# A weight ring of 14 places, teams of five, a gate stage in pairs and one store in a two-layer streaming kernel

**Profiler page.** How to read it: one execution, slowest core, us unless ns; L and a number is a source line. 1 busy time by engine, 2 the same in 40 slices (tenths; PEclk the granted TensorE clock), 3 DMA queues, 4 the chain that set the end, 5 groups by cost and what they waited for, 6 DMA issues and landing times.

```text
span 479.6 us, 11128 instructions; the slowest of 8 cores (468.0 to 479.6 us)
## 1 busy us (share of the span) xinstructions
PE 449.0 (94%) x4638; PEld 383.5 (80%) x4638; DVE 229.7 (48%) x648; ACT 151.9 (32%) x388; POOL 84.1 (18%) x220
## 2 busy tenths in 40 slices
PE   7999999999999999999999999999999997889790
PEld 7885588866779999999999999997755685669650
DVE  1836899977622345555553001464333656440331
ACT  4432435234542332222222113574403223230020
POOL 3030075401001312222221101251010111110000
PEclk9999999998999999999999999999999999989986
DMA  8999327408946999887775999834999999999608
GB/s 223 318 319 323 94 74 256 157 1 277 310 161 176 322 336 284 260 253 245 232 241 179 284 302 338 271 131 140 310 316 293 335 337 330 332 327 333 222 12 19
DMA packets 22505, 115.96 MB, mean 242 GB/s; under 512 B 5924, under 2 KB 6804, under 8 KB 11574
## 3 DMA queue, kind: packets, MB, share of 16 engines
q1 hardware_dynamic: 21814, 113.74, 76.1%
q0 software_dynamic: 496, 1.46, 0.8%
q10 hardware_dynamic: 144, 0.03, 0.0%
HBM read 113.42 MB, written 1.81 MB: 240 GB/s over the span
## 4 chain that ended last, share of the span: by engine, by line
PE 75%; DMA 10%; DVE 7%; ACT 2%; issue 2%; SPq 1%; DVEq 0%
PE psum L1011 28%; PE psum L1018 16%; PE psum L1126 9%; DMA ring<-in_weights 8%; PE psum L713 3%; PE psum L741 2%; DMA xk<-in_xk 2%; DVE bias_s L1581 2%; PE psum L737 2%; PE psum L882 1%; PE psum L732 1%; PE psum L843 1%; PE psum L802 1%; DVE score_m L1572 1%; PE psum L874 1%
## 5 line engine op out<-in xcount | busy, mean ns | idle before, releaser
L1011 PE MATMUL psum<-xg,ring 128*128 128x148 f32 (+1 forms) x832 | 105.6, 289 | 0.1
L1011 PEld LDWEIGHTS psum<-xg,ring 128*128 128x128 f32 x832 | 104.8, 190 | 0.4 <-ACT xg L1356 0.3
L1018 PE MATMUL psum<-ring,xg 128*32 128x256 f32 (+1 forms) x1344 | 71.5, 368 | 8.2 <-issue 6.9
L1018 PEld LDWEIGHTS psum<-ring,xg 128*32 128x32 f32 x1344 | 49.0, 111 | 29.3 <-issue 9.6
L1126 PE MATMUL psum<-hidden,ring 128*128 128x146 f32 x352 | 44.0, 287 | 0.0
L1126 PEld LDWEIGHTS psum<-hidden,ring 128*128 128x128 f32 x352 | 43.9, 189 | 0.0
L1855 DVE STREAM_TRANSPOSE turned_all<-psum 128x256 f32<-128x256 f32 (+1 forms) x30 | 13.0, 435 | 59.6 <-PE psum L1018 59.4
L1018 PE MATMUL psum<-ring,hidden 128*32 128x256 f32 x528 | 29.5, 382 | 0.0
L1787 DVE TENSOR_TENSOR conv_in<-psum,inv 128x132 f32<-128x132 f32 x44 | 12.8, 292 | 32.9 <-PE psum L1011 32.9
L1018 PEld LDWEIGHTS psum<-ring,hidden 128*32 128x32 f32 x528 | 25.3, 112 | 3.9 <-issue 0.7
L1390 ACT ACTIVATE silu<-conv 128x148 f32<-128x148 f32 x22 | 7.2, 327 | 60.9 <-DVE conv L1797 60.9
(11 more groups left out here) (355 smaller groups left out, 675.8 us busy)
## 6 DMA issues: line engine op xcount, KB each, us to landing
ring<-in_weights SPq DMA_DIRECT2D x84, 1024.0 KB, 10.3
ring<-in_weights SPq DMA_DIRECT2D x16, 896.0 KB, 7.5
xk<-in_xk SPq DMA_DIRECT2D x4, 528.0 KB, 9.2
ring<-in_weights SPq DMA_DIRECT2D x4, 512.0 KB, 16.2
key_b<-in_key SPq DMA_DIRECT2D x1, 1024.0 KB, 14.3
val_b<-in_val SPq DMA_DIRECT2D x1, 1024.0 KB, 16.5
x<-in_x SPq DMA_DIRECT2D x2, 296.0 KB, 14.4
ring<-in_weights SPq DMA_DIRECT2D x1, 544.0 KB, 6.7
```

Source lines behind the costliest of these rows:

```text
L1011: last = pe.matmul(bank(key, width), w_of[k], x_of(k), start=(k == 0), stop=(k == n - 1))
L1018: last = pe.matmul(out[ROWS * g:ROWS * g + ROWS], x[:, ROWS * j:ROWS * j + ROWS], quarter_of(units, k, g), start=start, stop=stop, skip_gr ...
```

**Starting point.**

| what | value |
|---|---|
| median of the timed runs | 484.21 us |
| profiled execution, own time / span of the slowest core | 481.37 / 479.6 us |
| PE busy in the span | 449.0 us (94%) |
| VectorE / ScalarE / GpSimd busy | 229.7 / 151.9 / 84.1 us |
| moved by DMA | 115.96 MB, mean 242 GB/s |
| packets, of those under 512 B | 22505, 5924 |

**Task.**

```python
# layer 0: mixer = sparse attention; layer 1: mixer = chunked gMLP; D_MODEL 1024, D_FF 2816
yp = yp + op                                             # mixer
fp, cp = conv_ffn(rms_norm(yp, norm_ffn[i]), zeros_past, ffn_w_up[i], ffn_conv_w[i], ffn_conv_b[i], ffn_w_down[i])
yp = ple_add(yp + fp, p_prompt[i], norm_ple[i], ple_w_gate[i], ple_w_proj[i])

def conv_ffn(h, past, w_up, conv_w, conv_b, w_down):
    a = h @ w_up                                         # 1024 -> 2 x 2816
    full = jnp.concatenate([past, a], axis=1)
    c = conv_b
    for j in range(CONV_W):
        c = c + conv_w[j] * full[:, j:j + T]
    return (jax.nn.silu(c[..., :D_FF]) * c[..., D_FF:]) @ w_down, full[:, T:]

def gmlp_mixer(h, w_in, v_g, w_s, b_s, w_out):
    z = jax.nn.gelu(h @ w_in)
    ...
    return (u * mixed) @ w_out, v

def ple_add(h, p, g, w_gate, w_proj):
    return h + jax.nn.sigmoid(rms_norm(h, g) @ w_gate) * (p @ w_proj)
```

**Modification.** Places, teams, pairs, order of loads, store.

- `ring2` grows from eight to nine places. Room for it comes from buffers that now share memory: `conv_in1` with layer 0's `conv_in`, `part_a` with `turned_all`, `vT` and `gated` with `xg_ple`; several buffers get wider for teams of five. `probs1` moves behind other buffers, and its first softmax exponential goes behind the last value projection in ScalarE's order.
- The order of places is new: a cycle of 14 up to layer 1's v half, then groups laid out by team.
- The up projection of layer 1 goes in teams of 5, 5, 4, 5 and 3 units, in place of 4, 4, 4, 4, 4 and 2.
- The gate stage of layer 1 does units 0 and 1 for all thirds first, then units 2 and 3. The statistics of the norm are taken within the first pair.
- The first units of u are loaded in the order 1, 2, 3, 0.
- The result leaves in one store after the last third.

```diff
-RING, RING2 = 5 * SLOT, 8 * SLOT
+RING, RING2 = 5 * SLOT, 9 * SLOT
-    fours = [[SLOT * i for i in (1, 2, 3, 4)], [RING + SLOT * i for i in (1, 2, 3, 0)], [RING + SLOT * i for i in (4, 5, 6, 7)]]
-    order = 2 * (fours[0] + fours[1] + fours[2] + [0]) + fours[0] + fours[1] + fours[2] + fours[0] + fours[1]
-    teams = [4, 4] + [min(4, FC - c) for c in range(0, FC, 4)] + [4, 4, 4, 4]
-    for at, n in enumerate(teams):
-        order += sorted(fours[(at + 2) % 3])[0:n]
+    front, back = [SLOT * i for i in range(5)], [RING + SLOT * i for i in range(9)]
+    cycle = front[1:5] + [back[i] for i in (2, 3, 4, 1, 5, 6, 7, 8)] + [front[0], back[0]]
+    order = 3 * cycle + front[1:5]
+    for group in (back[1:5], back[5:9], front, back[0:5], back[5:9], front, back[0:3], back[5:9], front[0:4], back[1:5], back[5:9]):
+        order += group
...
-UPS = [tuple(range(c, min(c + 4, FC))) for c in range(0, FC, 4)]
+UPS = [tuple(range(a, b)) for a, b in ((0, 5), (5, 10), (10, 14), (14, 19), (19, FC))]
...
+PAIRED = (GT,)
...
-        probs = [sb(f"probs{i}", [P, KEYS], F32, pb) for i in range(2)]
+        probs = [sb("probs0", [P, KEYS], F32, pb)]
...
+        probs.append(sb("probs1", [P, KEYS], F32, pb))
...
-        conv_in1 = sb("conv_in1", [P, KC, T1 + HALO])
+        conv_in1 = conv_in_all[:, :].rearrange("p (n t) -> p n t", n=MOST)
...
-        vT = sb("vT", [P, KC, T0])
+        vT = xg_ple[0]
-        gated = sb("gated", [P, KC, WIDE])
+        gated = xg_ple[1]
-        part_a = sb("part_a", [P, KC, PART])
+        part_a = turned_all[:, 0:KC, 0:PART]
...
+                if q in PAIRED and i < 2:
+                    return "pair_done", n_pair_done[q]
...
-            for u in [u for u in range(UNIT["up0", 0], len(UNITS)) if u not in ahead]:
+            late = list(range(UNIT["up0", 0], len(UNITS)))
+            gu = UNIT["gu", 0]
+            late[gu - late[0]:gu - late[0] + 4] = [gu + i for i in (1, 2, 3, 0)]
+            for u in [u for u in late if u not in ahead]:
                 load(u)
...
-            for j in range(THIRDS):
-                sp.wait_ge(x1_done, j + 1)
-                first, end = (0 if j == 0 else HALO + ROWS * j), HALO + columns_of(j).stop - (HALO if j == 2 else 0)
-                sp.dma_start(yT_out[:, :, first:end], x1[:, :, first:end]).then_inc(s_y, 16)
-            sp.wait_ge(s_y, 16 * THIRDS)
+            sp.wait_ge(x1_done, THIRDS)
+            sp.dma_start(yT_out[:, :, :], x1[:, :, :]).then_inc(s_y, 16)
+            sp.wait_ge(s_y, 16)
...
+            def first_of(q, x, ready, between):
+                units = [UNIT[TEAMS[q][0], m] for m in (0, 1)]
+                for j in range(THIRDS):
...
+                        pe.wait_ge(turned, n_turned[q - 1, j])
+                    for k in range(KC):
+                        if j == k == 0:
+                            for u in units:
+                                weight(u)
+                        if ready:
+                            ready(j, k)
+                        last = four(units, j, k, x[:, k, :], k == 0, k == KC - 1)
+                        if between:
+                            between(j, k)
+                last.then_inc(pair_done, 1)
...
             def in_gt(j, k):
-                if (j, k) == (1, 3):
+                if (j, k) == (2, 3):
                     stats_in_quarters("ple1", T1)
...
-                    if i < 2:
-                        exponential(i)
+                    if i == 0:
+                        exponential(0)
...
                     take(key)
+                    if key == ("v", 4):
+                        exponential(1)
```

More of the change, by code:

```diff
@@ L72 @@
 SLOT = 2048
-RING, RING2 = 5 * SLOT, 8 * SLOT
+RING, RING2 = 5 * SLOT, 9 * SLOT
 LOADS = 16
-GAP = 2048
+GAP = 2312
 def counts(keys):
@@ L177 @@
 DENSE = [k for k in BLOCKS if k[:2] not in (("up", 1), ("dn", 1), ("gt", 1)) and k[0] not in ("gu", "mx", "go")]
-UPS = [tuple(range(c, min(c + 4, FC))) for c in range(0, FC, 4)]
+UPS = [tuple(range(a, b)) for a, b in ((0, 5), (5, 10), (10, 14), (14, 19), (19, FC))]
+STARTS = {cs[0]: p for p, cs in enumerate(UPS)}
+MOST = 2 * max(len(cs) for cs in UPS)
 TEAMS = [("gu", (0, 1, 2, 3)), ("go", (0, 1, 2, 3))] + [("up1", cs) for cs in UPS] + [("dn1", ()), ("gt1", (0, 1, 2, 3))]
@@ L323, in bass_hybrid_step @@
         pb = ExitStack()
-        probs = [sb(f"probs{i}", [P, KEYS], F32, pb) for i in range(2)]
+        probs = [sb("probs0", [P, KEYS], F32, pb)]
         masked_all = sb("masked", [P, 2, TP], F32, pb)
         masked = [masked_all[:, a, :] for a in range(2)]
+        proj = [sb(f"proj{l}", [P, KC, WIDTHS[l]], F32, pb) for l in range(2)]
         probsT = [sb("probsT0", [P, 9, P], F32, pb)]
-        proj = [sb(f"proj{l}", [P, KC, WIDTHS[l]], F32, pb) for l in range(2)]
+        probs.append(sb("probs1", [P, KEYS], F32, pb))
         probsT.append(sb("probsT1", [P, 9, P], F32, pb))
@@ L341, in bass_hybrid_step @@
         v2 = hidden_all[:, KC * P:2 * KC * P].rearrange("p (n c) -> p n c", n=KC)
-        conv_in = [[sb(f"conv_in{i}{j}", [P, T0 + HALO]) for j in range(2)] for i in range(2)]
+        conv_in_all = sb("conv_in", [P, MOST * (T1 + HALO)])
+        conv_in = [[conv_in_all[:, (2 * i + j) * (T0 + HALO):(2 * i + j + 1) * (T0 + HALO)] for j in range(2)] for i in range(2)]
+        conv_in1 = conv_in_all[:, :].rearrange("p (n t) -> p n t", n=MOST)
         conv = [[sb(f"conv{i}{j}", [P, T0]) for j in range(2)] for i in range(2)]
         silu = [sb(f"silu{i}", [P, T0]) for i in range(2)]
-        turned_all = sb("turned_all", [P, KC, WIDE])
-        conv_in1 = sb("conv_in1", [P, KC, T1 + HALO])
-        conv_all = sb("conv_all", [P, KC, T1])
-        tap1 = sb("tap1", [P, KC, T1])
-        silu_all = sb("silu_all", [P, KC // 2, T1])
+        turned_all = sb("turned_all", [P, MOST, WIDE])
+        conv_all = sb("conv_all", [P, MOST, T1])
+        tap1 = sb("tap1", [P, MOST, T1])
+        silu_all = sb("silu_all", [P, MOST // 2, T1])
         gate_all = sb("gate_all", [P, KC, T1])
@@ L450, in bass_hybrid_step @@
         turned, n_turned = sem("turned"), counts(rounds)
+        pair_done, n_pair_done = sem("pair_done"), counts(PAIRED)
         third_op, n_third_op = sem("third_op"), counts([(s, j) for s in ("ffn1", "ple1") for j in range(THIRDS)])
@@ L605, in load @@
                     sp.wait_ge(product, waits["product"])
+                if "pair_done" in waits:
+                    sp.wait_ge(pair_done, waits["pair_done"])
                 if "third_done" in waits:
@@ L1012, in dense, with four @@
                 last.then_inc(product, 1)
-            def four(units, j, k, x, start, stop):
-                out = third_bank(j, 2 * len(units)).rearrange("p (i h f) -> p i h f", i=len(units), h=2)
+            def four(units, j, k, x, start, stop, at_=0):
+                out = psum[:, 4 + j, 2 * ROWS * at_:2 * ROWS * (at_ + len(units))].rearrange("p (i h f) -> p i h f", i=len(units), h=2)
                 for g in range(GROUPS):
@@ L1020, in four, with team @@
                 return last
-            def team(q, x, ready=None, between=None):
-                units = [UNIT[TEAMS[q][0], m] for m in TEAMS[q][1]]
+            def first_of(q, x, ready, between):
+                units = [UNIT[TEAMS[q][0], m] for m in (0, 1)]
                 for j in range(THIRDS):
                     if q == GU and j < 2:
+                        pe.wait_ge(freed, n_freed["gv", 2 + j])
+                    elif q != GU:
+                        pe.wait_ge(turned, n_turned[q - 1, j])
[9 more added lines that the diff above has]
+                last.then_inc(pair_done, 1)
+            def team(q, x, ready=None, between=None):
+                members = TEAMS[q][1]
+                if q in PAIRED:
+                    first_of(q, x, ready, between)
+                    members, ready = members[2:], None
+                units = [UNIT[TEAMS[q][0], m] for m in members]
+                for j in range(THIRDS):
+                    if q in PAIRED:
+                        pass
+                    elif q == GU and j < 2:
                         pe.wait_ge(freed, n_freed["gv", 2 + j])
@@ L1037, in team @@
                             ready(j, k)
-                        last = four(units, j, k, x[:, k, :], k == 0, k == KC - 1)
+                        last = four(units, j, k, x[:, k, :], k == 0, k == KC - 1, 2 if q in PAIRED else 0)
                         if between:
-                            between(j, k)
+                            between(j + THIRDS if q in PAIRED else j, k)
                     last.then_inc(third_done, 1)
@@ L1165, in _ @@
                     for k in range(kc):
-                        if (k0 + k) % 4 == 0:
-                            pe.wait_ge(hidden_put, n_hidden_put[(k0 + k) // 4])
+                        if k0 + k in STARTS:
+                            pe.wait_ge(hidden_put, n_hidden_put[STARTS[k0 + k]])
                         for j in range(THIRDS):
@@ L1175, in _ @@
```

(15 more changed lines are left out.)

**Forecast.** The prediction took layer 1 to be bound by the weight stream, with TensorE waiting for units. Its terms, 4.8 + 2.5 + 6 = 13 us, gave 471.5 us, range 465 to 479.

**After the run.** Change in run time: -3.7%.

The changed kernel is faster: 463.79 and 465.69 us, against 480.6 to 485.27 us before, a ratio of 0.9628 with a 95% interval of 0.9523 to 0.9734, or some 18 us. Two more of its executions, of 486.46 and 544.11 us, are left out of this, since TensorE's granted clock was lowered on two cores of the one and on four of the other; with them its median is 476.07 us. The forecast was 471.5 us, 465 to 479.

What follows compares the result with a forecast made beforehand.

Steps and rivals of the forecast that it cites:

- pairs: Layer 1's gate stage: its first half needs two units only, so the 2.8 us wait for the last unit goes; 2.5 us.
- the ring's term: Layer 1's weight stream: two more units fill the DMA engines' idle stretch, 6.3 us less 1.5; 4.8 us off down projection's start.
- store: End of the kernel: one store of whole rows takes 3 us where the queue waited 9.1 us; 6 us less, all on the path.
- attention: Layer 0, start of attention: the softmax exponential put later in ScalarE's order may cost half a microsecond while TensorE waits.
- the larger teams: Layer 1's up projection: teams of five start only when all five units have landed; 1.5 us given back.
- the chain behind the last matmul: VectorE and ScalarE work behind the last third of layer 1's gate stage: stays at about 2.3 us.
- The other side: Moved exponential and new places hold up attention, teams of five stall, outweighing all gains: 490 us; slower by over 1% 0.04.

**Why the prediction missed its range, though it had the causes.**

The change made the kernel some 18 us faster, from 482 us to 464 to 466 us. The main causes are two: one store of whole rows in place of three in small pieces (6.8 us gained with it alone on the kernel before, 8.8 us lost with it undone in the changed one against three stores of whole blocks, cores at full clock), and a weight stream that runs two units further ahead in layer 1 (5.0 us lost when the loads of the changed kernel were held back by two units). On one further chip a median core at full clock went from 473.7 to 460.2 us, 13.5 us; if they add up, the two causes make 11.8 us of it, and the other 1.7 us (teams, pairs, the later exponential) were not separated. I had forecast faster, by 13 us, to 471.5 us with a range from 465 us, and the two executions ended just below and just inside it, at 463.8 and 465.7 us, 464.7 us in the mean and so below the range.

The step that failed is the size of the ring's term: 4.8 us in the forecast, and 7.9 us off the up projection of the slowest core in the trace. By my terms, on the core that was slowest before (core 3): ring 4.8, measured 7.9; pairs 2.5, measured 1.7 (3.6 less 1.9); store 6, measured 7.4; attention half a microsecond lost, measured 2.1 us gained. That makes some 19 us where I had 13. A further part of the miss is the start: I read the terms in an execution of 481.4 us and took them off the median of 484.2 us.

- **The ring.** The prediction said that the DMA engines' idle stretch at 312 to 336 us would take in two more units, 6.3 us of the stream, less 1.5 us given back by the larger teams, so 4.8 us. The mechanism is right: the idle time in that stretch fell from 14.0 to 8.2 us on core 3, more had landed when the up projection began, and two units less of lead cost 5.0 us. The size failed by the core that counts. The stream had served core 3 worst: by 355 us 83.8 MB had come in there, against 84.8 MB on core 6, one of the best served, and after the change 87.0 and 86.6 MB. So core 3 gained three units, not two. Its up projection shrank from 68.1 to 60.2 us, that of core 6 from 61.0 to 60.2 us, and 60.2 to 60.6 us is what all eight took afterwards. Nor was anything given back by the larger teams, since their units had landed in time; with the loads held back they did wait, 3.0 to 4.3 us. Before, the cores' spans lay 11.6 us apart, after, 1.9 us. The median core of the profiled executions gained 14.0 us, the slowest 17.6 us. The time is that of the slowest core, and I had added up terms for one core and never asked what would become of the distance between them. That the distance comes back with the lead taken away is shown in part only: held back, the full-clock cores lay 6.6 us apart over all executions, in place of 4.5 us.
- **The gate in pairs.** The prediction credited the pairs with 2.5 us, the wait for the last unit. The wait went, but the pairs were not needed for the time. With them undone the gate waited up to 2.2 us again and the cores took 461.0 us against 460.2 us; at the lower clock 476.9 us against 477.8 us; on the kernel before with one store the cores took 466.3 us with the pairs and 466.4 us without. The prediction also kept the chain behind the last matmul at about 2.3 us. It grew from 1.9 to 3.5 us on core 3: the three thirds now finish within 6.6 us and take 2.2 us each of VectorE and ScalarE, one after the other.
- **The store.** The prediction took 3 us for one store, an estimate with no row behind it, and so 6 us off, all of it on the path. The queue's wait fell from 9.1 to 1.9 us, and from the last addition to the end it is 2.7 us, from 10.1 us, so 7.4 us on core 3. The path was right, the size was a little short. That the pieces are the cost is shown: three stores of whole blocks, pieces of 672 to 1008 bytes, waited 1.4 us at most, and three of column thirds, 72 to 136 bytes, 10 to 11 us. The Trainium skill, in "DMA: Bandwidth & Descriptors" (Specifications), puts the smallest piece for full rate at 512 bytes, with a read-modify-write below it; the trace agrees with the side on which each store fell, while the mechanism is not visible in it.
- **Attention.** The prediction charged half a microsecond for the later exponential. TensorE reached attention's output projection at 144.2 us on core 3, not 146.3 us. TensorE's wait at about 108 us for ScalarE's copy of the last value projection fell from 1.73 to 0.45 us, and the clock no longer dips behind it. The gain is that dip: the five cores that had none before came there at 144.2 to 145.7 us, and all eight come at 143.8 to 145.3 us after. That this is the exponential's doing fits the order of the work, but it was not run alone.
- **The other side.** The rival of a slower kernel by stalls of the teams of five did not come about: the up projection has one wait left, 2.7 us for VectorE at its end, and before the change TensorE stood still for 3.0 us near the same point.

What the prediction left out altogether is the clock. On a further chip most cores of the changed kernel ran from about 348 us to the end at a granted clock of 0.81, and its median was 480.7 us, against 490.1 us for the kernel before. At that clock its cores still were 10.5 us ahead of those of the kernel before (477.8 against 488.3 us), but they got there more often: the fastest executions there were 480.4 us for the changed kernel and 477.4 us for the kernel before. Kernels built on the changed one did the same on another of the chips. The gain of 18 us is that of executions at full clock.

**What to carry to other kernels.**

Ask of a store or load how many bytes each partition's run has before asking how many transfers there are: the same 336 KB took 2 us in whole rows and 10 us in runs of about 100 bytes, and that two of the three small-piece stores left before the last addition did not make up for it. Where a stage is bound by a stream, look for the last idle stretch of the DMA engines ahead of it; a unit of room that reaches into it can move the stage by one unit's time, until the compute engine sets the pace. For a time taken from the slowest core, list all cores first: here two more places took 7.9 us off a stage on the core that the stream served worst and 0.8 us on one that it served best.

**What the runs showed of the hardware.**

**A third level of the clock.** A granted clock of 0.81, from 346 to 351 us on to the end of layer 1, was seen in kernels with 14 places and with 13. Windows of the changed kernel (core 0, of an execution of 481.1 us on another chip); columns: window in us, its length, then busy us and instructions of TensorE, its weight loads, VectorE, ScalarE and GpSimd, then TensorE's granted clock, the busy share of the DMA engines, and GB/s:

```profile
320.00:340.00 20.00, 20.00 (x276) 14.91 (x274) 7.02 (x19) 9.66 (x26) 3.97 (x8) 1.00 0.60 211
340.00:360.00 20.00, 20.00 (x291) 12.12 (x293) 6.23 (x16) 2.59 (x4) 2.30 (x5) 0.89 0.87 291
360.00:400.00 40.00, 40.00 (x540) 19.68 (x536) 17.14 (x27) 10.11 (x25) 2.83 (x6) 0.81 0.90 279
400.00:440.00 40.00, 39.00 (x604) 23.34 (x600) 16.72 (x30) 11.62 (x29) 4.06 (x9) 0.81 0.92 293
```

It costs the changed kernel some 18 us a core (477.8 against 460.2 us). It came to pairs of cores: with the gate not in pairs, cores 2, 3, 6 and 7 were at 0.95 over the span and 0, 1, 4 and 5 at 0.99 to 1.00. TensorE had been busy without a gap for some 200 us when it fell, since about 145 us, and had begun the output stage of the gMLP at 343 us. On that chip the kernels with the new layout had 33 of 40 pairs lowered (the changed kernel), 37 of 48 (loads held back) and 37 of 48 (gate not in pairs), the kernel before 20 of 100, and with one store and pairs 5 of 24. On another chip three kernels with the new layout had 51 of 56 lowered, the kernel before 5 of 28, and with one store none of 16. On a third chip neither layout had any, and on the chip of the result the changed kernel had one of 16 at 0.93 and two more at 0.82 to 0.84. It fell before the first team of five starts (352 to 355 us), and the loads held back did not prevent it. What in the new kernels makes it more frequent stays open. The Trainium skill, "TensorE: Matmul & The Clock Gate" (Part 1, the peak-current limiter), describes a level of 13/16, which is 0.81, for a whole die once three of its cores run dense matmuls. The level agrees. The rest does not: all eight cores were busy from about 145 us on and none fell before 346 us, and of a die's four cores only two fell at times. Here the measurement decides.

**The dip after a short wait.** On cores 0, 3 and 7 of the kernel before, the clock fell to half its speed (0.50 in windows of 1 us, that is 1.2 in place of 2.4 GHz) for some 3 us about 110 us in, just after TensorE's wait for ScalarE. All eight cores had that wait of 1.73 us, and three of them the dip. Core 3, the wait and the windows, before and then after:

```profile
108.85 0.59 PE L727 MATMUL psum<-v_parts,sum_groups 128*16 128x256 f32 x2 [1.73 <-ACT v_parts L1223]
108.00:112.00 4.00, 3.15 (x10) 1.90 (x11) 3.00 (x8) 1.56 (x5) 1.51 (x3) 0.77 0.76 262
112.00:116.00 4.00, 4.00 (x19) 2.47 (x18) 2.47 (x4) 2.21 (x6) 0.00 (x0) 0.81 0.99 279
```

```profile
107.49 0.59 PE L738 MATMUL psum<-v_parts,sum_groups 128*16 128x256 f32 x2 [0.45 <-ACT v_parts L1259]
108.00:112.00 4.00, 3.29 (x15) 1.89 (x15) 3.35 (x9) 2.02 (x6) 1.51 (x3) 1.00 0.85 270
112.00:116.00 4.00, 3.80 (x24) 2.88 (x23) 3.96 (x10) 2.34 (x8) 0.00 (x0) 1.00 0.94 354
```

Those three cores reached the output projection at 146.3 to 147.0 us, the other five at 144.2 to 145.7 us. Over all profiled executions, 7 of 24 cores had the dip with the old order of the exponential, none of 64 with the new.

**Small stores, apart and together.** In one execution each, the wait for the three small-piece stores was 5.5 to 9.9 us when the cores came to them up to 8 us apart, and 9.9 to 11.3 us when they came within 2.5 us of each other; the one store took 1.8 to 2.0 us with cores 5.8 us apart and 1.9 us with cores 1.9 us apart. That the stores of several cores hold each other up fits this and was not tested apart.
